# Output projection in split operands, with two top-k units per tile step

## The edit

Five things change together. The merge stage stores `merged` in two parts: `hi`, a copy rounded to fp32r, and `lo`, the rest. The residual stage splits `w_out` in the same way, at its start and in 16 blocks of 512 columns (`lo` over `w_out` in place), and the product becomes three one-pass products, hi·hi + lo·hi + hi·lo. The step is now a half tile (a slot), with one unit of tile 0 in each of slots 4 to 11, so two per tile, in tiles 2 to 5. The turned h2 of tile 0 is also written straight into the buffer that the queries read. The stores of x1, h2 and the turned h2 wait and count separately, the turned h2 has one buffer, x is loaded into the x1 buffer, and the sample rows of the modulation are stored already repeated and loaded over the prompt's rows for the last tile.

```diff
@@ LateMods.store
-        sp.dma_start(self.d["modrows"][:, n * 512:(n + 1) * 512], self.rows[c % 2][:]).then_inc(self.stored[c % 2], 16)
+        cols = slice(n * 512, (n + 1) * 512)
+        sp.dma_start(self.d["modrows"][0:1, cols], self.rows[c % 2][0:1, :]).then_inc(self.stored[c % 2], 16)
+        sp.dma_start(self.d["modrows_s"][:, cols].rearrange("(b t) n -> b t n", t=DEC_T),
+                     bc(self.rows[c % 2][1:self.NR, :].unsqueeze(1), [DEC_B, DEC_T, 512])).then_inc(self.stored[c % 2], 16)
@@ merge_stage, sync, each chunk
-                sp.dma_start(d["mergedT"][:, c, :], out[c % 2][:]).then_inc(merged_stored[c % 2], 16)
+                sp.wait_ge(hi_made, 3 * (c + 1))
+                sp.dma_start(d["mergedT_hi"][:, c, :], out_hi[:].bitcast(F32)).then_inc(hi_stored, 16)
+                sp.wait_ge(lo_made, 3 * (c + 1))
+                sp.dma_start(d["mergedT_lo"][:, c, :], out[c % 2][:]).then_inc(merged_stored[c % 2], 16)
@@ merge_stage, scalar, each chunk
                 late.move_parts(act, c)
+                if c:
+                    act.wait_ge(hi_stored, 16 * c)
+                    act.wait_ge(lo_made, 3 * c)
+                for j in range(3):
+                    act.wait_ge(merged, 3 * c + j + 1)
+                    nc.scalar.activation(out_hi[:, BLOCK_COLS[j]], out[c % 2][:, BLOCK_COLS[j]], ACT.Copy).then_inc(hi_made, 1)
@@ merge_stage, vector, end of each chunk
+                for j in range(3):
+                    cols = BLOCK_COLS[j]
+                    dve.wait_ge(hi_made, 3 * c + j + 1)
+                    nc.vector.tensor_tensor(out[b][:, cols].bitcast(F32R), out[b][:, cols], out_hi[:, cols].bitcast(F32), ALU.subtract).then_inc(lo_made, 1)
@@ TopK.query
-            pe.wait_ge(self.h2T_loaded, 16 * (k // PH + 1))
+            if k == 0:
+                pe.wait_ge(self.first_h2T, 1)
+            else:
+                pe.wait_ge(self.h2T_loaded, 16 * (k // PH))
@@ residual_stage, sync
-            for i in range(NT - 2):
-                load(i + 2, i % 2, P)
-                store(i, i % 2, P)
-                if i == 0:
-                    sp.wait_ge(out_stored[0], 48)
-                    top.load_h2T(sp, d, 0)
...
+            load_m(0)
+            load_m(1)
+            load_x(0)
...
+            load_x(1)
             top.load_small(sp, d)
             sp.dma_start(w_pq, d["w_pq"]).then_inc(d["w_peer_loaded"], 16)
...
+            for i in range(NT + 1):
+                if i + 2 <= NT:
+                    load_m(i + 2)
+                if i >= 1:
+                    store_h2T(i - 1)
+                if i == NT - 1:
+                    sp.wait_ge(x1_step, NT)
+                    load_sample_rows("gt1", 2, sample_gt1_loaded)
+                store_x1(i)
+                store_h2(i)
...
+                if i + 2 <= NT:
+                    load_x(i + 2)
+            store_h2T(NT)
+            sp.wait_ge(h2T_stored, 16 * (NT + 1))
             top.load_h2T(sp, d, 1)
@@ residual_stage, tensor
-                for kk in range(DK):
-                    mm = nc.tensor.matmul(psY[b][0:rows, c * 512:(c + 1) * 512], mT[b][:, kk, 0:rows], w[:, kk, c * 512:(c + 1) * 512],
-                                          start=(kk == 0), stop=(kk == DK - 1))
+                for k in range(DK):
+                    if i == 0:
+                        pe.wait_ge(w_lo_made, DK * c + k + 1)
+                    passes = (m_hi[b], w_hi), (m_lo[b], w_hi), (m_hi[b], w_lo)
+                    for n, (mm_of, w_of) in enumerate(passes):
+                        mm = nc.tensor.matmul(psY[b][0:rows, cols], mm_of[:, k, 0:rows], w_of[:, k, cols],
+                                              start=(k == 0 and n == 0), stop=(k == DK - 1 and n == 2))
...
+            for j in range(SLOTS_R):
+                u, u_next = unit_of(j), unit_of(j + 1)
                 if u is not None:
                     top.turn_query(pe, u)
+                mult(j // 2, j % 2)
+                if u_next is not None:
...
                     for part in range(4):
+                        top.query(pe, u_next, part)
+                if u is not None:
+                    top.score(pe, u)
+                if turned_in(j) is not None:
+                    turn(turned_in(j))
+            turn(NT)
@@ residual_stage, scalar
+            act.wait_ge(d["w_out_loaded"], 16)
+            for c in range(2):
+                for k in range(DK):
+                    cols = slice(c * 512, (c + 1) * 512)
+                    nc.scalar.activation(w_hi[:, k, cols], w[:, k, cols], ACT.Copy).then_inc(w_hi_made, 1)
...
+                if i == 0:
+                    nc.scalar.activation(top.h2T[:], psT[:], ACT.Copy).then_inc(top.first_h2T, 1)
+                else:
+                    act.wait_ge(h2T_stored, 16 * i)
+                nc.scalar.activation(h2T[:, :, 0:rows], psT[:, :, 0:rows], ACT.Copy).then_inc(h2T_ready, 1)
@@ residual_stage, vector
+            for c in range(2):
+                for k in range(DK):
+                    cols = slice(c * 512, (c + 1) * 512)
+                    dve.wait_ge(w_hi_made, DK * c + k + 1)
+                    nc.vector.tensor_tensor(w_lo[:, k, cols], w[:, k, cols], w_hi[:, k, cols].bitcast(F32), ALU.subtract).then_inc(w_lo_made, 1)
...
+            for j in range(SLOTS_R):
+                i, c = divmod(j, 2)
+                if c == 1:
+                    add_x(i)
+                if unit_of(j) is not None:
+                    find_best(unit_of(j))
+                if c == 1:
+                    make_h2(i)
```

More of the change, by code:

```diff
@@ L1513, in move_query, with move_qT, move_key_scores @@
         self.move(act, self.q_sb[r, :], self.psq[r, :], self.q_mult, k + 1, self.q_moved)
[L1515 removed]
+    def move_qT(self, act, k):
         r = slice(0, self.rows_of(k))
         self.move(act, self.qT[:, :, r], self.psT[:, :, r], self.q_turned, k + 1, self.qT_moved)
+    def move_key_scores(self, act, k):
+        r = slice(0, self.rows_of(k))
         if k:
@@ L1520, in move_scores @@
         self.move(act, self.sc[r], self.pss[r], self.key_mult, k + 1, self.keys_moved)
+    def move_scores(self, act, k):
+        self.move_qT(act, k)
+        self.move_key_scores(act, k)
     def softmax_of(self, act, k):
@@ L1604, in ids_and_gates, with residual_stage @@
             self.nc.vector.tensor_scalar(self.gates[r, cols], self.ex[r, :], self.rsum[r, :], 0.5, ALU.mult, ALU.mult).then_inc(self.gates_ready, 1)
-def residual_stage(nc, d, ident, w, w_pq, top, units):
+def residual_stage(nc, d, ident, w, w_lo, w_pq, top):
+    FIRST_UNIT = 4
+    SLOTS_R = 2 * (NT + 1)
     with ExitStack() as ctx:
@@ L1611, in residual_stage @@
         rows_of = {n: m.sb(n, [P, D]) for n in ("gt1", "g2", "sh2")}
-        sample_rows = {n: m.sb(f"{n}_s", [NS, D]) for n in ("gt1", "g2", "sh2")}
-        mT = [m.sb(f"mT{b}", [P, DK, P]) for b in range(2)]
-        x = [m.sb(f"xr{b}", [P, D]) for b in range(2)]
+        w_hi = m.sb("w_out_hi", [P, DK, D], F32R)
+        m_hi = [m.sb(f"mT_hi{b}", [P, DK, P], F32R) for b in range(2)]
+        m_lo = [m.sb(f"mT_lo{b}", [P, DK, P], F32R) for b in range(2)]
         x1 = [m.sb(f"x1{b}", [P, D]) for b in range(2)]
+        gated = m.sb("gated_y", [P, D])
         h2 = [m.sb(f"h2{b}", [P, D]) for b in range(2)]
-        h2T = [m.sb(f"h2T{b}", [P, DK, P]) for b in range(2)]
+        h2T = m.sb("h2T", [P, DK, P])
         ss = m.sb("ss2", [P, 1])
@@ L1623, in residual_stage @@
         s = m.sem
-        rows_loaded, sample_rows_loaded, mT_loaded = s("rows2_loaded"), s("sample_rows_loaded"), [s(f"mT_loaded{b}") for b in range(2)]
+        rows_loaded, sample_gt1_loaded, sample_rows_loaded, mT_loaded = s("rows2_loaded"), s("sample_gt1_loaded"), s("sample_rows_loaded"), [s(f"mT_loaded{b}") for b in range(2)]
         in_loaded = [s(f"in_loaded{b}") for b in range(2)]
-        half_set, y_mult, x1_step, x1_ready, x1_squared = s("half_set"), s("y_mult"), s("x1_step"), s("x1_ready"), s("x1_squared")
+        half_set, w_hi_made, w_lo_made = s("half_set"), s("w_out_hi_made"), s("w_out_lo_made")
@@ L1627, in residual_stage @@
+        y_mult, x1_step, x1_ready, x1_squared = s("y_mult"), s("x1_step"), s("x1_ready"), s("x1_squared")
         rms_step, rms, h2_step, h2_ready, turned, h2T_ready = s("rms2_step"), s("rms2"), s("h2_step"), s("h2_ready"), s("turned"), s("h2T_ready")
-        out_stored = [s(f"out_stored{b}") for b in range(2)]
+        x1_stored, h2_stored, h2T_stored = [s(f"x1_stored{b}") for b in range(2)], [s(f"h2_stored{b}") for b in range(2)], s("h2T_stored")
         block = ctx.enter_context(nc.Block())
-        def tiles(eng, body):
-            for i in range(NT + 1):
-                body(i, i % 2, NS if i == NT else P, i // 2)
@@ L1636, in residual_stage, with rows_in, unit_of, turned_in @@
-        early = lambda i, n: i < n
-        def unit_of(i):
-            return i - 3 if 0 <= i - 3 < units else None
+        def rows_in(i):
+            return NS if i == NT else P
+        def unit_of(j):
```

(193 more changed lines are left out.)

34 lines of the change are left out of this document (13 added, 21 removed).

## The program it belongs to

```python
merged = sigmoid(g_attn) * (attn @ w_attn_o) + sigmoid(g_conv) * ((b_gate * conv_y) @ w_conv_o)
x = x + gt1 * (merged @ w_out)
h2 = rms_norm(x, norm2) * (1 + sc2) + sh2
x = x + gt2 * peer(h2, w_peer_q, sub_keys, peer_u, peer_v)

def block(tb):                              # peer, 128 tokens at a time
    q = (tb @ w_pq).reshape(128, 8, 2, 128)
    s = einsum('thpd,hpkd->thpk', q, sub_keys)
    sv, si = top_k(s, 16)                   # 16 best of 128 keys, twice
    cand = sv[:, :, 0, :, None] + sv[:, :, 1, None, :]
    cs, ci = top_k(cand.reshape(128, 8, 256), 16)
    e = i1 * 128 + i2                       # ids of 16 experts per head
    g = softmax(cs)
    a = gelu(einsum('td,thkd->thk', tb, u[e]))
    return einsum('thk,thkd->td', g * a, v[e])
```

## Where the time went without the edit

| | |
|---|---|
| time, median of 3 runs | 4054.9 us (4051.69 to 4055.84) |
| span of the profiled execution | 4052.1 us |
| TensorE (PE) busy | 3017.3 us, 74% |
| VectorE (DVE) busy | 2588.7 us, 64% |
| ScalarE (ACT) busy | 529.0 us, 13% |
| GpSimd (POOL) busy | 1100.7 us, 27% |
| first to last product with `w_out` (L1696) | 1103.7 to 1269.1 us |
| first gather issued in the peer stage | 1302.47 us |

### Its profile

The page is one execution under the profiler, slowest core; times in us unless marked ns, Lnnn a source line. Parts: engine busy times, 40 slices in busy tenths (PEclk is TensorE's granted clock), DMA queues, the critical chain, the costliest instruction groups (busy, mean ns, idle before and its releaser), DMA issues.

```text
span 4052.1 us, 44738 instructions
## 1 busy us (share of the span) xinstructions
PE 3017.3 (74%) x16270; PEld 1477.3 (36%) x16270; DVE 2588.7 (64%) x6556; ACT 529.0 (13%) x1607; POOL 1100.7 (27%) x1202
## 2 busy tenths in 40 slices
PE   6998999999997666666666666666666666666655
PEld 2548999988744222221222122222122222211111
DVE  3764434452246777777777777777777777777765
ACT  1223333341011000000000000000000000000000
POOL 2330000000001233333333333333333333333332
PEclk8999999999998888888888888888888888888887
DMA  6112222225553999999999999999999999999998
GB/s 220 59 47 93 82 69 71 74 103 191 209 198 138 389 413 412 414 416 419 406 416 416 411 412 411 417 411 413 411 414 414 414 413 408 421 412 413 415 417 344
DMA packets 218133, 1278.77 MB, mean 316 GB/s; under 512 B 27444, under 2 KB 49188, under 8 KB 79750
## 3 DMA queue, kind: packets, MB, share of 16 engines
q0 software_dynamic: 152064, 1107.36, 66.6%
q1 hardware_dynamic: 65848, 168.54, 11.6%
HBM read 1237.05 MB, written 40.80 MB: 315 GB/s over the span
## 4 chain that ended last, share of the span: by engine, by line
DMA 32%; PE 21%; issue 7%; POOL 5%; DVE 2%; ACT 0%; DVEq 0%; POOLq 0%; ACTq 0%
DMA rows<-in_uv,ids 32%; PE acc_peer L2000 12%; PE ps_h_spread L1988 8%; POOL rows L1937 5%; DVE rows L2041 2%; PE ps_query L1472 1%; PE ps_scores L1494 0%; DVE dots L2041 0%; PE ps_query L1480 0%; ACT qT_p L1509 0%; DVE x_now L2072 0%; DVE acc_peer L2070 0%; DVEq L2052 0%; DVE key_scores_rest L1544 0%; DVE pair_scores L1559 0%
## 5 line engine op out<-in xcount | busy, mean ns | idle before, releaser
L2041 DVE CUSTOM_DVE_ANT_0 rows<-rows,ps_h_spread 128x1024 f32<-128x1024 f32 x1056 | 1279.8, 1220 | 647.8 <-DMA rows<-in_uv,ids 349.6
L1937 POOL DMA_INDIRECT rows<-in_uv,ids x1056 | 993.7, 941 | 1738.8 <-PE acc_peer L2000 1483.8
L1988 PE MATMUL ps_h_spread<-h_now,ident 32*128 32x512 f32 x4224 | 724.7, 760 | 905.3 <-DVE dots L2041 900.1
L2000 PE MATMUL acc_peer<-rows,coef_spread 128*32 128x512 f32 x4224 | 776.9, 875 | 0.6 <-DVE coef_spread L2058 0.6
L1988 PEld LDWEIGHTS ps_h_spread<-h_now,ident 32*128 32x128 f32 x4224 | 185.9, 206 | 1230.1 <-DVE dots L2041 1159.6
L2000 PEld LDWEIGHTS acc_peer<-rows,coef_spread 128*32 128x32 f32 x4224 | 143.4, 143 | 591.9 <-issue 474.6
L828 PE MATMUL conv_bank<-hi_part,w_hi 128*128 128x352 f32 x960 | 317.6, 331 | 10.0 <-DVE w_lo L821 10.0
L1472 PE MATMUL ps_query<-wide,h2T_now 128*128 128x256 f32 (+1 forms) x1152 | 321.9, 408 | 0.3 <-DMA h2T_now<-h2T_d 0.2
L828 PE MATMUL conv_bank<-hi_part,w_lo 128*128 128x352 f32 x960 | 308.7, 322 | 0.0
L828 PE MATMUL conv_bank<-h_lo,w_hi 128*128 128x352 f32 x960 | 308.5, 321 | 0.0
L1472 PEld LDWEIGHTS ps_query<-wide,h2T_now 128*128 128x128 f32 (+1 forms) x1152 | 202.0, 191 | 255.9 <-issue 231.8
(11 more groups left out here) (210 smaller groups left out, 3212.0 us busy)
## 6 DMA issues: line engine op xcount, KB each, us to landing
w_raw<-in_w_units SPq DMA_DIRECT2D x56, 512.0 KB, 3.7
rows<-in_uv,ids POOLq DMA_INDIRECT x1056, 11.1
w_ada_late<-in_w_ada SPq DMA_DIRECT2D x16, 1024.0 KB, 6.9
gates_d<-gate_tanh SPq DMA_DIRECT2D x16, 528.0 KB, 2.6
gate<-gates_d SPq DMA_DIRECT2D x16, 528.0 KB, 4.0
w_qkv<-in_w_qkv SPq DMA_DIRECT2D x3, 2048.0 KB, 15.6
h2T_d<-h2T SPq DMA_DIRECT2D x9, 512.0 KB, 4.5
h2T_now<-h2T_d SPq DMA_DIRECT2D x9, 512.0 KB, 8.0
```

The costliest lines, as they stand in the source:

```text
L1937: nc.gpsimd.indirect_dma_start(ring[r][:], None, d["uv"], bass.IndirectOffsetOnAxis(ap=top.idsT[t % 2][:, n:n + 1], axis=0)).then_inc(land ...
L1988: mm = nc.tensor.matmul(psB[g % 2][:, c * HALF:(c + 1) * HALF], bc(ident[at:at + NS, col:col + 1], [NS, P]), h2[t % 2][at:at + NS, c * HAL ...
L2000: mm = nc.tensor.matmul(acc[NS * i:NS * i + NS, c * HALF:(c + 1) * HALF], spread[q % 4][:, i, :], ring[(G * q + i) % R][:, D + c * HALF:D ...
L2041: nc.vector.tensor_tensor_reduce(ring[r][:, 0:D], ring[r][:, 0:D], psB[g % 2][:], 1.0, 0.0, ALU.mult, ALU.add, a[q % 2][:, i:i + 1]).then_ ...
```

## A guess before measuring

It took TensorE to bound the tile step before and VectorE from the first unit on after the change. The gather stage starts near 1288 instead of 1301, 13 us less, with nothing changed behind it: 4042 us, range 4034 to 4054.

## Measured

The kernel needs nearly the same time, 0.43% less.

The changed kernel takes 4035.97 us (median of 4 runs, 4033.92 to 4039.41). The kernel before took 4055.37 us beside it (4 runs, 4051.69 to 4056.87). The ratio is 0.9957, 95% interval [0.9945, 0.9968], so it is faster; the medians lie 19.4 us apart. The profiled execution is 4033.2 us long, 18.9 us shorter than that of before.

The account below looks back on a forecast made before the run.

Parts of the forecast that it names:

- TensorE bounds the step before: Tile steps of the kernel before: VectorE waits 5.17 us per tile for the projection; tiles follow each other after 18.72 us.
- About 10.5 us per projection, scaled from 0.161 us for 352 columns: Projection with w_out: 48 one-pass products of 512 columns replace 32 passes taking 13.7 us; 3 us less per tile.
- VectorE becomes the bound at two units per step: From the first unit on: four full-width operations take 5.0 us, a unit 8.6, so a step with two takes 22.2 us.
- The merge's end and the first load, 3 us more: Added copy, subtraction and store at the merge's end, about 2 us; first load twice as large, about 1 us.
- First unit at 1160, four steps to 1249, first gather near 1288 us: Timeline from VectorE's first top-k unit to the gather stage, which starts near 1288 instead of 1301: 13 us less.
- The two units of the tail move into tiles 2 to 5: Behind TensorE's last product: the two top-k units left there, VectorE 29.48 us busy in 33, move into earlier tiles.
- The way to the other side, a merge slowed by the new copies: Merge: copies and subtractions delay the next weights' split 2 us in each of eight chunks; 16 us, 4058 us; slower 0.09.
- Nothing behind the first gather changes: Behind the start of the gather stage: no change in time, since its gathers set their own pace.

## Looking back

### Why the prediction was right in the time and wrong in one cause

The main cause of the gain is the one-pass product: with one top-k unit per tile step it brings the first gather 18.9 us nearer. The earlier start of the first unit adds 7.3 us, and two units per tile step take 9.6 us back. A top-k unit is work for one head of tile 0, mostly on VectorE, that runs beside the projection with `w_out` on TensorE. Read as the distance from the last product of the merge to the first gather of the peer stage, in steps that follow each other:

| step | distance, us | difference |
|---|---|---|
| kernel before | 207.7 | |
| split stores, split w_out, separate stores, half-tile slots, turned h2 in place; fp32 product, one unit per step from tile 3 | 208.8 | +1.1 |
| first unit in tile 2 instead of 3 | 201.5 | -7.3 |
| three one-pass products | 182.7 | -18.9 |
| two units per step: the changed kernel | 192.2 | +9.6 |

The kernels of the second and third rows multiply only the hi parts. The times agree in direction: 4053.36, 4045.74 and 4028.09 us for the second to the fourth row, beside 4052.45 to 4052.86 us of the kernel before, and 4035.97 us for the changed kernel beside 4055.37. The changed kernel did not run beside the others, so by time the last step is worth 7.9 us, or 5.0 by what each gained over the kernel before beside it.

The steps depend on their order. With the fp32 product, two units per step shorten the distance by 2.4 us, and the one-pass product behind that is worth 6.9 us more, about as much as the earlier start. What holds in both orders is the sum: 9.3 of the 15.5 us for product and doubling together, 6.2 for all else.

- **TensorE bounds the step before: right.** With one unit per step the fp32 product gives a step of 18.7 us and the one-pass products 15.97 us, TensorE busy without a gap in both.
- **About 10.5 us per projection, scaled from 0.161 us for 352 columns: nearly right.** By the columns alone that scaling gives 11.2 us and not 10.5. Measured, the passes follow each other after 0.227 us, so 48 take 10.9 us, 2.8 less than 13.7.
- **VectorE becomes the bound at two units per step: right.** The forecast step was 22.2 us, the measured one 22.33. That is why the same product is worth 18.9 us at one unit per step and only 6.9 us at two: with two, the fp32 product makes the step 23.10 us and the one-pass products 22.33.
- **The merge's end and the first load, 3 us more: low.** From the merge's last product to the first load it is 7.39 us instead of 4.51, and from there to the first projection 6.36 instead of 4.50: 4.7 us more. Most of it is hidden: behind the first two tiles TensorE waits for the query weights anyway (5.19 us, until 1140.58), and with one fp32 product and the first unit in tile 3 as before, the first gather comes only 1.1 us further behind the merge.
- **First unit at 1160, four steps to 1249, first gather near 1288 us: the size was off.** They came at 1156.84, 1246.2 and 1285.77. The stretch behind the last unit was forecast at 39 us and took 39.6. The first gather came 16.7 us earlier instead of 13, and most of the 3.7 us between lies in the start of the first unit, which was 3.2 us earlier than the estimate.
- **"The two units of the tail move into tiles 2 to 5", listed as a thing removed: this step failed as a cause.** The forecast counted the doubling as a gain and never compared it with one unit per step at the faster product. With one unit per step and the one-pass products the kernel takes 4028.09 us, and the distance is 9.6 us shorter than in the changed kernel. Doubled, the units fill VectorE in tiles 2 to 5 (84.87 of 89 us) while TensorE waits, and then leave it nearly empty in the last 39 us (14.97 busy), where TensorE's two last products stand alone. One unit does leave the tail at no cost, because the first one starts a tile earlier.
- **Left out: the turned h2 written in place.** It lets the first query start at 1140.58 us, with the landing of the query weights. With it stored and loaded back in the otherwise unchanged kernel the query waited until 1150.03 us and the time was 4047.83 us, 11.9 more (10.4 us of the distance). That is more than the product alone is worth in the changed kernel. The prediction had this only inside its estimate of 1160 us for the first unit, for which it gave no working, and did not name it. So the good time owes something to luck: a gain booked to the doubling stood in for one that came from elsewhere. What the write in place is worth at one unit per step wasn't run.
- **The way to the other side, a merge slowed by the new copies: did not happen.** TensorE stays busy 120 of 120 us there with as many instructions.
- **Nothing behind the first gather changes: held within the scatter.** From the first gather to the end it is 2749.6 us before and 2747.4 after; in the experiments it lay between 2746.5 and 2749.9, without a relation to the edit. Of the 18.9 us between the two profiled executions, 15.5 are the distance, 1.2 an earlier end of the merge (within its scatter of 3 us) and 2.2 this part; the last two are not explained by anything run here.

The Trainium skill ("FP8 and Floating Point Precision", TensorE Precision Notes) says that true FP32 takes four passes through the array. The traces bear that out closely: a product of 512 columns took 2 x 0.43 us in fp32 and 0.227 us as one pass on operands rounded to fp32r, a ratio of 3.8.

### What to carry to other kernels

When two queues of work run beside each other, compare the side work of a step with the main work before packing it. With the one-pass product two units per step made VectorE the bound, left the later steps without anything to hide behind and cost 9.6 us; with the slower fp32 product, where a step with two units took 23.10 us and both engines were nearly full (TensorE busy 88.9 and VectorE 83.1 of 89 us), the same packing shortened the distance by 2.4 us. A faster product is worth what its engine is still the bound for: the same 2.8 us per tile were worth 18.9 us or 6.9 us. And look at what releases the first piece of the side work: in the changed kernel, a store and reload through a queue full of large loads would have cost 10.4 us of a gain of 15.5.

### What the runs showed of the hardware that was not expected

The issue of a 512 KB store took 16.4 us on SyncE's queue behind an 8 MB load (the next tile's store of the same size took 0.43 us to issue at 1148.64 us), so a transfer issued after it starts late even if its data are ready. With the turned h2 of tile 0 stored and loaded back, its copy was done at 1129.0 us and its store was issued at 1139.66. In the changed kernel:

```profile
1109.88 0.43 SPq L1715 DMA_DIRECT2D wide<-in_w_pq  x1
...
1123.97 16.41 SPq L1698 DMA_DIRECT2D x_d<-x  x1
1140.43 0.43 SPq L1702 DMA_DIRECT2D h_d<-h  x1
```

TensorE was slower after its long waits. The turn of tile 5, after 9.35 us of idle time, took 1.97 us and the next ones 1.04 and 1.03; the first projection's passes, after 12.70 us of idle time, started 0.43 us apart and then 0.23, which fits 1.2 and 2.4 GHz (512 columns each). The granted clock was 0.50 in the 4 us from tile 5's turn on and 1.00 from 1254 to 1274 us, and 0.85 over the whole stretch behind the last unit.

```profile
1246.29 1.97 PE L1769 MATMUL psT<-ident,h 128*128 128x128 f32 x8 [9.35 <-DVE h L1878]
1259.95 1.04 PE L1769 MATMUL psT<-ident,h 128*128 128x128 f32 x8
1271.93 1.03 PE L1769 MATMUL psT<-ident,h 128*128 128x128 f32 x8
```

```profile
1109.16 0.63 PE L1758 MATMUL psY<-w_out_hi,mT_lo 128*128 128x512 f32 x1
1109.59 0.63 PE L1758 MATMUL psY<-w_out_lo,mT_hi 128*128 128x512 f32 x1
...
1112.15 0.39 PE L1758 MATMUL psY<-w_out_hi,mT_hi 128*128 128x512 f32 x1
1112.37 0.39 PE L1758 MATMUL psY<-w_out_hi,mT_lo 128*128 128x512 f32 x1
```

The Trainium skill ("TensorE: Matmul & The Clock Gate", What's actually happening) has the throttled state as the default and activity as what releases it; by that rule packing units, which makes TensorE wait, costs clock as well. The trace agrees in kind: 0.97 in the tiles with two units, 1.00 in the run with one unit per step.
